# Own-row projections of a hybrid streaming encoder: split single passes in place of plain float32 weights

## The chip, the cores and the metric

One Trainium2 chip, all 8 cores, one program on each. The time is the device time of the slowest core in microseconds. Most executions agree within 0.3%, but the three timed runs of this kernel spread over 1%.

## What is computed

One layer of a streaming encoder for a prompt of 512 rows and a sample of 64 rows, model width 1024. All of it is float32:

```
proj = rmsnorm(x) @ w_in            # q k v, z, gates, b_x, b_gate, c_q c_f c_i c_g
x += concat[gated_delta(q,k,v) * silu(z), rg_lru(b_x) * gelu(b_gate),
            hgrn2(c_q,c_f,c_i) * silu(c_g)] @ w_out
x += cross_attention(rmsnorm(x), mem_k, mem_v)      # 256 memory rows
x += (silu(gate) * val) @ w_down                    # after w_up and a width-3 causal conv
y  = rmsnorm(x)
```

It also returns the memory's keys and values (w_k, w_v) and the states of the mixers.

## The kernel before, in words

Seven cores share the prompt, one holds the sample. Every core runs the recurrences over its prefix, padded to L = 512 rows, but needs outputs for its own last W = 76 rows only. So the projections that a recurrence needs (k, v, b_x, c_f, c_i and the gate scalars) are made for all 512 rows, channels on partitions, and those that only the own rows need (q; bg_cq, which is b_gate with c_q; z; c_g) are made for the last N = 80 rows, rows on partitions, and turned afterwards by TensorE.

Weights come from DRAM in slots of 128x1024 float32 (`SLOTS`, line 94), through four buffers `raw` in this stage. A projection has 8 parts, one for each 128 of the model width; q, bg_cq and z have four slots of two parts with 512 columns, c_g two slots of four parts with 256 columns.

A slot in `SPLIT` (lines 118 to 126) is cut into a high part WH, a copy that ScalarE rounds to fp32r (`split_weights`, line 1710), and a low part WL, the difference that GpSimd takes (`split_low`, line 2086). There are three buffers for such pairs ahead of w_out. The normed input lies in the same form, XH and XL. A part is then three matmuls in single passes, high by high, high by low and low by high (lines 839 to 855). Before the change this holds for the full-row projections, for w_k and w_v (two row tiles, so six matmuls to a part) and for later weights, but not for q, bg_cq, z and c_g: these use plain float32, the raw slot and XO = XH + XL for the 80 rows (line 863), which GpSimd adds up in `own` (line 2162).

All engines follow one list that `schedule` writes (line 198), each taking its own items from it in order. SP loads the slots in order; a raw buffer is free when its slot's matmuls are done, or, for a slot that is split, when its low part is done (`released`, line 555). A slot's split is placed behind the last part of an earlier slot (`SPLIT_AFTER`, line 139): the later of the slot that used the same pair of buffers and the one four slots before.

The core of the list is the gated-delta rule: 4 tiles of 128 rows, two head pairs p, 19 phases each (`gdn_phases`, line 175): rows, decay, mask, L, turn, then T and X for six levels of the inverse, vnew, o. A phase goes round TensorE, ScalarE, VectorE and GpSimd. GpSimd's share is the diagonals of the next tile (line 2208), the mask (line 2212) and the level blocks (line 2199), made two levels ahead. The inverse of a tile is begun on VectorE (lines 1549 to 1562). Between phases stand the HGRN2 steps and a list `fill` of projection parts: c_i, q, bg_cq, z, c_g, w_k, w_v. The loop in lines 286 to 304 hands out fill items so that the cost given keeps step with the weight of the phases passed:

```
while f < len(fill) and given * steps < step * whole:
    out += [fill[f]] if fill[f] else []
    given += cost(fill[f])
    f += 1
```

`cost` is 1 for a part, with `FILL_COST` for some kinds, and 0.1 for other items. `hg_prep` (steps 2 to 4) turns c_f and c_i into the decay and its running sums on VectorE (scan at line 1512) and ScalarE. `mem_split` cuts the memory rows for w_k into XH and XL.

Of the kernel before, what the change touches and what calls it, by code (L numbers as in the profile page):

```python
# [5 lines left out]
F32 = mybir.dt.float32  # L6
# [19 lines left out]
P = 128  # L26
# [56 lines left out]

NARROW = ("gates", "k", "v", "b_x", "c_f", "c_i")
OUTS = [("gates", 0)] + [("b_x", i) for i in range(2)] + [("k", i) for i in range(4)] + [("v", i) for i in range(4)]
OUTS += [(kind, i) for kind in ("c_f", "c_i") for i in range(2)] + [("q", 0), ("bg_cq", 0), ("z", 0), ("c_g", 0)]
# [31 lines left out]
def splits(n):  # L118

    kind = OUTS[SLOTS[n][0]][0]  # L120
    return kind in NARROW or kind in ("w_k", "w_v", "down") or kind == "up" and n % 5 in UP_SPLIT and n < UP_PLAIN

# [71 lines left out]
KEPT = 3  # L194
FILL_COST = {"w_k": 1.5, "w_v": 1.5, "c_g": 0.5}


def schedule():
# [3 lines left out]
    def parts(kind, i=0):  # L202

        g = G_OF[(kind, i)]
        got, low = [], []
        for n in range(FIRST_SLOT[g], LAST_SLOT[g] + 1):
            for k in range(K_OF[kind]):
                got += [("part", g, n, k)] + low
                low = []
            for m in [m for m in SPLIT if SPLIT_AFTER.get(m) == n]:  # L210

                if OUTS[SLOTS[m][0]][0] in ("w_k", "w_v"):
                    low += [(x, m, piece, 2) for piece in range(2) for x in ("w", "low")]
                else:
                    got += [("w", m, 0, 1), ("low", m, 0, 1)]
        return got + low
# [22 lines left out]
    got = parts("b_x", 0)  # L239
    out += got[:6] + [("norm",)] + got[6:8] + [("params",), ("exps",)] + got[8:] + [("post", 0), ("post", 1), ("own",)]  # L240

# [17 lines left out]

    q, bg, z, cg, wk = parts("q"), parts("bg_cq"), parts("z"), parts("c_g"), parts("w_k", 0)  # L260
    g, take = G_OF[("q", 0)], [[("take", G_OF[(kind, 0)])] for kind in ("bg_cq", "z", "c_g")]
    fill += q[:2] + [("mem_split", 0)] + q[2:4] + [("mem_split", 1)] + q[4:6] + [("mem_split", 2)] + q[6:]
    fill += turned("q")[0] + [("mem_split", 3)] + bg[:2] + [("turn", g)] + bg[2:4] + [("tap", g, 0)] + bg[4:5] + [("tap", g, 1)] + bg[5:6]
    fill += [("tap", g, 2)] + bg[6:7] + [("tap", g, 3)] + bg[7:] + turned("bg_cq")[0]
    fill += z[:2] + turned("bg_cq")[1][:1] + take[0] + z[2:3] + [("post", g)] + turned("bg_cq")[1][1:] + z[3:5] + [("l2sq", 4), ("rg_y",)] + z[5:]
    fill += turned("z")[0] + cg[:4] + turned("z")[1][:1] + cg[4:] + turned("c_g")[0] + wk[:2] + turned("c_g")[1][:1] + wk[2:4] + take[1] + take[2]
    fill += turned("z")[1][1:] + turned("c_g")[1][1:] + wk[4:6] + [("l2", 4)] + wk[6:] + [("post", G_OF[("w_k", 0)])]
    fill += narrow("w_k", 1) + narrow("w_v", 0) + parts("w_v", 1)
# [6 lines left out]
    def cost(x):  # L275
        return FILL_COST.get(OUTS[x[1]][0], 1) if x and x[0] == "part" else 0.3 if x is None else 0.1

# [33 lines left out]
    out += wo[2:] + [("mix_out",), ("late",)]  # L311
    def cut(items, *at):

        got, n = [[]], 0
        for x in items:
            if len(got) <= len(at) and n == at[len(got) - 1] and x[0] == "part":
                got.append([])
            n += x[0] == "part"
            got[-1].append(x)
        return got  # L320


    a, b = cut(parts("w_out", 1), 2)
# [32 lines left out]
def build(nc, x, cache_mem_k, cache_mem_v, state_a_conv, state_a_S, state_b_conv, state_b_h, state_c_S,  # L356
# [5 lines left out]
    with ctx:  # L362
# [34 lines left out]

        XO = sb("XO", [P, KC, N])
        Kn = sb("Kn", [P, 2, D])
# [122 lines left out]
        def operand(kind, kk):  # L522

            if kind == "w_out":
                m, x, t = kk // 2, kk % 2, slice(WIN, P)
                return (qT4[:, x, t], qT4[:, 2 + x, t], gateT[:, x, N - W:N], cqT[:, x, t])[m]
            if kind in LATE:
                return (qT if kind == "w_o" else xw)[:, kk, :]
            return XO[:, kk, :]

# [70 lines left out]
        norm_dve = Steps(sem("norm_dve"), [(0, ["rec", "diag"])])  # L601
        own_pool = Steps(sem("own_pool"), [(0, ["own"])])

# [194 lines left out]
        def _(pe):  # L798
# [3 lines left out]
            def part(g, n, k):  # L802
# [5 lines left out]
                if begins:  # L808
                    if g == 0:
                        pe.wait_ge(*start_dve.at(0, "mix"))  # L810
                    if kind == "q":
                        pe.wait_ge(*own_pool.at(0, "own"))
                    if PREV[g] is not None and not (kind in ("w_k", "w_v") and g > G_WK):

                        pe.wait_ge(*freed(PREV[g], BANK[g]))
                    if g == G_WK:
                        pe.wait_ge(*mem_act.at(KC, "hi"))
# [888 lines left out]
        def _(act):  # L1706
# [16 lines left out]
            def mem_split(x):  # L1723

                act.wait_ge(slot_done, LAST_SLOT[G_OF[("c_i", 1)]] + 1)
                act.wait_ge(*own_pool.at(0, "own"))
                two = slice(2 * x, 2 * x + 2)
# [349 lines left out]
        def _(pool):  # L2077
# [83 lines left out]

            def own():

                pool.wait_ge(*feed_dve.at(0, f"lo{KC - 1}"))
                pool.tensor_tensor(XO[:], XH[:, :, N0:L].bitcast(F32), XL[:, :, N0:L].bitcast(F32), ALU.add).then_inc(*own_pool.did(0, "own"))

            def post(g):
# [82 lines left out]
            def last():  # L2250
# [5 lines left out]
            handlers = {"last": last, "start": start, "consts": consts, "post": post,  # L2256
                        "store_states": store_states, "own": own, "rg": rg, "gdn": gdn, "hg": hg, "low": split_low, "mem_split": mem_split, "late": late}
            for what, *args in SCHED:
# [81 lines left out]
```

## Time and profile before

| what | us |
|---|---|
| median of 3 runs | 512.07 (507.72 to 512.84) |
| the profiled execution | 504.95 |
| its span on the slowest core (core 7) | 503.2 |
| spans of the 8 cores | 495.2 to 503.2 |
| TensorE busy in the span | 450.5 (90%) |
| VectorE, ScalarE, GpSimd busy | 289.0, 236.3, 253.0 |

The mean granted TensorE clock is between 0.969 and 0.982 of full speed on all cores. Matmul records overlap, since matmuls are pipelined: the time from one start to the next tells what a matmul takes, and the chain of waits shows it without the overlap. The engines are written PE (TensorE matmuls), PEld (its weight loads), DVE (VectorE), ACT (ScalarE), POOL (GpSimd) and SP (SyncE).

### The profile page before, as it was taken

How to read it: one execution, taken by the hardware profiler on the slowest of the kernel's cores; microseconds unless marked ns; L12 is line 12 of the kernel's file. 1: busy time of each engine (PE TensorE's matmuls, PEld its weight loads, DVE VectorE, ACT ScalarE, POOL GpSimd, SP SyncE). 2: the span in 40 equal slices, each digit the busy share in tenths (PEclk: the TensorE clock that was granted, in tenths of full speed). 3: DMA queues.
4: the chain of work that ended last, by engine and by line, in shares of the span. 5: the costliest groups of instructions: out<-in, count | busy, mean ns of one | idle time of the engine just before them, and what ended most of it. 6: DMA issues, size and time to landing. Idle time of an engine off the chain costs nothing.

```text
span 503.2 us, 6320 instructions; the slowest of 8 cores (495.2 to 503.2 us)
## 1 busy us (share of the span) xinstructions
PE 450.5 (90%) x2134; PEld 306.9 (61%) x2134; DVE 289.0 (57%) x590; ACT 236.3 (47%) x408; POOL 253.0 (50%) x228
## 2 busy tenths in 40 slices
PE   3999959989979999878996899999999999998983
PEld 3576747858857568657875888534545555554541
DVE  1379999997444736565569333311233556556884
ACT  2826656865334384354333333424236543535652
POOL 1645827844343327457456762200066777748732
PEclk9999979999979999999999899999999999999998
DMA  7369621220023532422114221299998799698900
GB/s 203 105 190 279 201 85 42 85 83 1 1 60 111 172 120 85 167 83 86 43 42 169 80 88 53 76 338 312 340 322 303 246 322 301 221 322 290 333 0 24
DMA packets 25895, 80.30 MB, mean 160 GB/s; under 512 B 3902, under 2 KB 6901, under 8 KB 25863
## 3 DMA queue, kind: packets, MB, share of 16 engines
q1 hardware_dynamic: 24977, 77.13, 46.9%
q0 software_dynamic: 800, 2.74, 1.6%
q8 instruction: 17, 0.28, 0.2%
q14 instruction: 15, 0.12, 0.1%
q10 hardware_dynamic: 86, 0.03, 0.0%
HBM read 77.09 MB, written 2.80 MB: 159 GB/s over the span
## 4 chain that ended last, share of the span: by engine, by line
PE 50%; DVE 32%; issue 7%; ACT 6%; DMA 3%; POOL 1%; SPq 0%; DVEq 0%; ACTq 0%
PE pg L800 34%; PE pm L800 11%; DVE t_kvT L1279 5%; DMA t_kvT<-in_x_dram 2%; DVE t_uv L1323 2%; DVE t_WL L1227 2%; DVE t_xbT L1279 2%; DVE t_more_WL L1227 2%; DVE t_kvT L1274 1%; ACT L1708 1%; DVE t_pre_m L1265 1%; PE pm L1042 1%; DVE t_uv L1316 1%; DVE t_ug L1316 1%; ACT t_WH L1708 1%
## 5 line engine op out<-in xcount | busy, mean ns | idle before, releaser
L2092 POOL TENSOR_TENSOR t_WL<-t_raw,t_WH 128x512 fp32r<-128x512 f32 (+2 forms) x57 | 101.8, 1797 | 121.6 <-ACT t_WH L1708 121.3
L800 PE MATMUL pm<-t_tmp 128*128 128x128 f32 x344 | 53.6, 283 | 4.5 <-ACT t_tmp L1708 2.4
L1708 ACT ACTIVATE t_WH<-t_raw 128x512 fp32r<-128x512 f32 (+2 forms) x59 | 46.3, 806 | 23.3 <-PE pg L800 13.7
L800 PEld LDWEIGHTS pm<-t_tmp 128*128 128x128 f32 x344 | 48.2, 196 | 14.0 <-issue 7.8
L800 PE MATMUL pg<-t_XH,t_WH 128*128 128x512 f32 (+1 forms) x120 | 53.0, 441 | 0.5 <-issue 0.5
L1708 ACT ACTIVATE t_tmp<-pm 128x512 f32<-128x512 f32 (+1 forms) x52 | 27.5, 530 | 53.3 <-PE pm L1042 36.3
L800 PE MATMUL pg<-t_XL,t_WH 128*128 128x512 f32 (+1 forms) x120 | 48.6, 405 | 0.0
L800 PE MATMUL pg<-t_XH,t_WL 128*128 128x512 f32 (+1 forms) x120 | 48.2, 402 | 0.0
L2199 POOL TENSOR_TENSOR t_tmp<-t_tmp,t_lev 128x256 f32<-128x256 f32 x40 | 30.5, 771 | 24.5 <-PE pm L1042 10.4
L1708 ACT ACT_TABLE_LOAD x27 | 34.6, 1283 | 1.9 <-PEq L2324 1.4
L800 PE MATMUL pg<-t_WH,t_XH 128*128 128x512 f32 x64 | 28.8, 450 | 4.4 <-DVE t_Kn L1242 3.2
L1569 DVE SCALAR_TENSOR_TENSOR t_tmp<-pm,t_tmp 128x256 f32<-128x256 f32 x32 | 13.5, 423 | 31.9 <-PE pm L800 31.7
L800 PE MATMUL pg<-t_raw,t_XO 128*80 128x512 f32 (+1 forms) x64 | 30.1, 560 | 0.0
L1279 DVE SCALAR_TENSOR_TENSOR t_kvT<-t_pre_m,t_par,t_kvT 128x512 f32<-128x512 f32 x24 | 29.1, 1213 | 0.9
L800 PEld LDWEIGHTS pg<-t_XH,t_WH 128*128 128x128 f32 (+1 forms) x120 | 22.7, 189 | 7.1 <-issue 1.6
L800 PEld LDWEIGHTS pg<-t_XH,t_WL 128*128 128x128 f32 (+1 forms) x120 | 22.6, 188 | 6.4 <-issue 0.3
L800 PEld LDWEIGHTS pg<-t_XL,t_WH 128*128 128x128 f32 (+1 forms) x120 | 22.7, 189 | 5.8 <-issue 1.2
L1708 ACT ACTIVATE t_tmp<-pg 128x512 f32<-128x512 f32 (+1 forms) x24 | 11.7, 489 | 30.3 <-PE pg L800 16.6
L800 PE MATMUL pg<-t_WL,t_XH 128*128 128x512 f32 x64 | 25.8, 403 | 0.0
L800 PE MATMUL pg<-t_WH,t_XL 128*128 128x512 f32 x64 | 25.5, 399 | 0.0
L2092 POOL TENSOR_TENSOR t_WL<-t_last_raw,t_WH 128x1024 fp32r<-128x1024 f32 x9 | 22.0, 2460 | 5.5 <-ACT t_WH L1708 5.5
L1318 DVE TENSOR_SCALAR t_ug<-pg,t_par 128x74 f32<-128x74 f32 x22 | 6.8, 349 | 26.8 <-PE pg L800 26.8
(364 smaller groups left out, 1027.3 us busy)
## 6 DMA issues: line engine op xcount, KB each, us to landing
t_raw<-in_weights_dram SPq DMA_DIRECT2D x76, 512.0 KB, 5.0
t_more_raw<-in_weights_dram SPq DMA_DIRECT2D x30, 512.0 KB, 5.9
t_last_raw<-in_weights_dram SPq DMA_DIRECT2D x28, 512.0 KB, 6.4
t_kvT<-in_x_dram SPq DMA_DIRECT2D x4, 512.0 KB, 8.8
t_tmp<-in_mem_prompt_dram SPq DMA_DIRECT2D x1, 1024.0 KB, 11.2
t_Kn<-in_cache_mem_k_dram SPq DMA_DIRECT2D x1, 1024.0 KB, 12.0
t_Vn<-in_cache_mem_v_dram SPq DMA_DIRECT2D x1, 1024.0 KB, 14.0
out_dram<-t_Kn POOLq DMA_DIRECT2D x1, 1024.0 KB, 6.9
```

The lines of the kernel that those rows point to most:

```text
L800: return pe.matmul(out, lhsT, rhs, start=start, stop=stop)
L1042: q = pe.transpose(half_of(level_banks(p, l)[0], 1)[:, h, :], T(2)[:, h, :], ident[:])
L1227: v.tensor_tensor(low_of(n), buffer(n), high_of(n).bitcast(F32), ALU.subtract).then_inc(w_low["dve"], 1)
L1265: v.tensor_tensor(pre[:, PRE:PRE + L], ps, R[:], ALU.mult).then_inc(*post_dve.did(g, "evac"))
L1279: v.scalar_tensor_tensor(acc, pre[:, j:j + L], par[:, wcol[j]:wcol[j] + 1], acc, ALU.mult, ALU.add).then_inc(*post_dve.did(g, f"tap{j}"))
L1316: q = v.scalar_tensor_tensor(o, x_, w, o, ALU.mult, ALU.add)
L1318: q = v.tensor_scalar(o, x_, w, col("f_b", ch), ALU.mult, ALU.add)
L1323: v.tensor_tensor(o, ug[:, i % 2], o, ALU.mult).then_inc(*post_dve.did(g, "prod"))
L1569: v.scalar_tensor_tensor(T(2), Rx, -1.0, T(2), ALU.mult, ALU.add).then_inc(*did(f"X{l}"))
L1708: return act.activation(out, in_, fn, **kw)
L2092: q = pool.tensor_tensor(low_of(n)[:, m], buffer(n)[:, m], high_of(n)[:, m].bitcast(F32), ALU.subtract)
L2199: pool.tensor_tensor(level_block(p, l), T(10), over(lev[:, l, :], 2), ALU.mult).then_inc(*mine.did(c, f"B{l}"))
```

## The change

q, bg_cq, z and c_g join the kinds whose slots are split, in two pieces as w_k's and w_v's. Their parts become three matmuls each, with the last 80 rows of XH and XL as the stationary side. XO, the step `own` and the waits for it go. The fill's costs change, splits cost nothing in it, and the fill around these projections is cut anew by parts, since the lists now hold splits too; the silu steps of z and c_g move behind `l2`.

```
+OWN_KINDS = ("q", "bg_cq", "z", "c_g")
+IN_TWO = OWN_KINDS + ("w_k", "w_v")
...
-    return kind in NARROW or kind in ("w_k", "w_v", "down") or kind == "up" and n % 5 in UP_SPLIT and n < UP_PLAIN
+    return kind in NARROW or kind in IN_TWO or kind == "down" or kind == "up" and n % 5 in UP_SPLIT and n < UP_PLAIN
...
-FILL_COST = {"w_k": 1.5, "w_v": 1.5, "c_g": 0.5}
+FILL_COST = {"w_k": 1.5, "w_v": 1.5, "q": 0.8, "bg_cq": 0.8, "z": 0.8, "c_g": 0.4}
...
-                if OUTS[SLOTS[m][0]][0] in ("w_k", "w_v"):
+                if OUTS[SLOTS[m][0]][0] in IN_TWO:
                     low += [(x, m, piece, 2) for piece in range(2) for x in ("w", "low")]
...
-    out += got[:6] + [("norm",)] + got[6:8] + [("params",), ("exps",)] + got[8:] + [("post", 0), ("post", 1), ("own",)]
+    out += got[:6] + [("norm",)] + got[6:8] + [("params",), ("exps",)] + got[8:] + [("post", 0), ("post", 1)]
...
-    q, bg, z, cg, wk = parts("q"), parts("bg_cq"), parts("z"), parts("c_g"), parts("w_k", 0)
+    q, bg = cut(parts("q"), 2, 4, 6), cut(parts("bg_cq"), 2, 4, 5, 6, 7)
+    z, cg, wk = cut(parts("z"), 2, 3, 5), cut(parts("c_g"), 4), cut(parts("w_k", 0), 2, 4, 6)
...
-    fill += turned("z")[0] + cg[:4] + turned("z")[1][:1] + cg[4:] + turned("c_g")[0] + wk[:2] + turned("c_g")[1][:1] + wk[2:4] + take[1] + take[2]
-    fill += turned("z")[1][1:] + turned("c_g")[1][1:] + wk[4:6] + [("l2", 4)] + wk[6:] + [("post", G_OF[("w_k", 0)])]
...
+    fill += turned("z")[0] + cg[0] + turned("z")[1][:1] + cg[1] + turned("c_g")[0] + wk[0] + turned("c_g")[1][:1] + take[1] + take[2]
+    fill += wk[1] + [("l2", 4)] + turned("z")[1][1:] + turned("c_g")[1][1:] + wk[2] + wk[3] + [("post", G_OF[("w_k", 0)])]
...
-        return FILL_COST.get(OUTS[x[1]][0], 1) if x and x[0] == "part" else 0.3 if x is None else 0.1
+        return FILL_COST.get(OUTS[x[1]][0], 1) if x and x[0] == "part" else 0.3 if x is None else 0.0 if x[0] in ("w", "low") else 0.1
...
-                    if kind == "q":
-                        pe.wait_ge(*own_pool.at(0, "own"))
...
+                elif kind in OWN_KINDS:
+                    o, own_t = bank(BANK[g])[0:N, 0:COLS[kind]], slice(N0, L)
+                    mm(o, XH[:, kk, own_t], wh, begins, False)
+                    mm(o, XH[:, kk, own_t], wl, False, False)
+                    q = mm(o, XL[:, kk, own_t], wh, False, ends)
...
-            def own():
-
-                pool.wait_ge(*feed_dve.at(0, f"lo{KC - 1}"))
-                pool.tensor_tensor(XO[:], XH[:, :, N0:L].bitcast(F32), XL[:, :, N0:L].bitcast(F32), ALU.add).then_inc(*own_pool.did(0, "own"))
```

`cut`, which splits a list ahead of given parts, is the function that stood further down in `schedule`, moved up.

## Rows read from the trace of the kernel before

**Rows 1.** Busy time of each engine in five stretches, core 7.

```profile
core 7: us, PE busy (x) PEld busy (x) DVE busy (x) ACT busy (x) POOL busy (x), PEclk, DMA share, GB/s
...
26.00:112.00 86.00, 78.12 (x326) 59.01 (x324) 80.51 (x120) 51.85 (x78) 52.83 (x52) 0.95 0.45 140
...
152.00:177.00 25.00, 24.52 (x132) 15.83 (x130) 16.32 (x51) 8.84 (x22) 8.83 (x10) 1.00 0.44 141
177.00:199.00 22.00, 20.93 (x140) 16.40 (x139) 8.99 (x24) 14.72 (x28) 11.66 (x14) 1.00 0.31 104
...
216.00:240.00 24.00, 19.26 (x113) 15.59 (x111) 14.58 (x27) 10.91 (x21) 15.66 (x19) 1.00 0.27 88
240.00:280.00 40.00, 33.23 (x188) 27.86 (x189) 29.38 (x57) 13.56 (x29) 23.43 (x25) 0.98 0.26 89
```

**Rows 2.** Waits of TensorE in 200 to 280 us: total, times, longest.

```profile
PE pg L800 <- DVE t_Kn L1242: 3.2, 2, 1.9
PE pg L1030 <- DVE t_tmp L1561: 2.7, 2, 2.5
PE pm L1030 <- DVE t_tmp L1561: 2.0, 1, 2.0
PE pm L800 <- POOL t_tmp L2199: 1.7, 1, 1.7
PE pm L800 <- ACT t_tmp L1708: 1.4, 2, 1.1
```

**Rows 3.** Groups of TensorE's instructions by form: the plain projections.

```profile
L800 PE MATMUL pg<-t_raw,t_XO 128*80 128x512 f32 x48 | 25.3, 621 | 0.0
...
L800 PE MATMUL pg<-t_raw,t_XO 128*80 128x256 f32 x16 | 4.8, 379 | 0.0
```

**Rows 4.** The chain of waits (start, us, what): parts of c_i, bg_cq, c_g.

```profile
122.53 0.71 PE pg L800 x3
...
170.08 0.86 PE pg L800 x2
...
199.63 0.43 PE pg L800 x2
```

**Rows 5.** GpSimd's timeline; the chain of waits at the same taps.

```profile
34.93 2.02 POOL L2165 TENSOR_TENSOR t_XO<-t_XH,t_XL 128x640 f32<-128x640 f32 x1
...
35.55 1.95 DVE t_xbT L1279
...
40.38 0.76 DVE t_xbT L1279
```

**Rows 6.** Timelines of ScalarE and GpSimd: one w_k slot's split.

```profile
187.94 1.14 ACT L1708 ACTIVATE t_WH<-t_raw 128x512 fp32r<-128x512 f32 x2
...
189.12 2.50 POOL L2092 TENSOR_TENSOR t_WL<-t_raw,t_WH 128x512 fp32r<-128x512 f32 x2
```

**Rows 7.** Timelines of GpSimd and TensorE: the first mask, the first tile's inverse.

```profile
113.26 0.73 POOL L2212 TENSOR_TENSOR t_tmp<-t_tmp,t_upto_m 128x256 f32<-128x256 f32 x1 [6.64 <-ACT t_tmp L1708]
...
122.09 0.44 PE L1030 MATMUL pg<-t_ident,t_tmp 128*128 128x128 f32 x2 [0.25 <-DVE t_tmp L1561]
```

**Rows 8.** Timelines of VectorE and TensorE, and the chain of waits, near 140 us.

```profile
138.18 3.71 DVE L1512 TENSOR_TENSOR_SCAN t_cbT<-t_ones,t_cbT 128x128 f32<-128x128 f32 x8
...
142.36 1.19 PE L800 MATMUL pg<-t_tmp 128*128 128x128 f32 x4 [3.21 <-DVE t_tmp L1569]
...
143.98 1.71 PE pg L800 x2
```

**Rows 9.** Timelines of GpSimd and VectorE: one operation with and without a split beside it.

```profile
212.20 1.52 POOL L2092 TENSOR_TENSOR t_WL<-t_raw,t_WH 128x512 fp32r<-128x512 f32 x1 [1.56 <-ACT t_WH L1708]
...
212.61 1.40 DVE L1561 TENSOR_TENSOR t_tmp<-t_ident,t_tmp 128x256 f32<-128x256 f32 x1
...
220.80 0.43 DVE L1561 TENSOR_TENSOR t_tmp<-t_ident,t_tmp 128x256 f32<-128x256 f32 x1
```

**Rows 10.** ScalarE's timeline: w_k's second split.

```profile
191.94 1.15 ACT L1708 ACTIVATE t_WH<-t_raw 128x512 fp32r<-128x512 f32 x2 [2.49 <-DMA t_raw<-in_weights_dram]
```

**Rows 11.** ScalarE's timeline: one of three table loads in 212 to 218 us.

```profile
212.14 1.28 ACT L1708 ACT_TABLE_LOAD   x1
```

More of the change, by code:

```diff
@@ L258, in schedule, with cut @@
     fill += narrow("c_i", 0) + [("hg_prep", 3)] + narrow("c_i", 1) + [("hg_prep", 4)]
-    q, bg, z, cg, wk = parts("q"), parts("bg_cq"), parts("z"), parts("c_g"), parts("w_k", 0)
-    g, take = G_OF[("q", 0)], [[("take", G_OF[(kind, 0)])] for kind in ("bg_cq", "z", "c_g")]
[L262 to L265, printed above, removed]
-    fill += turned("z")[0] + cg[:4] + turned("z")[1][:1] + cg[4:] + turned("c_g")[0] + wk[:2] + turned("c_g")[1][:1] + wk[2:4] + take[1] + take[2]
-    fill += turned("z")[1][1:] + turned("c_g")[1][1:] + wk[4:6] + [("l2", 4)] + wk[6:] + [("post", G_OF[("w_k", 0)])]
+    def cut(items, *at):
+        got, n = [[]], 0
+        for x in items:
+            if len(got) <= len(at) and n == at[len(got) - 1] and x[0] == "part":
+                got.append([])
+            n += x[0] == "part"
+            got[-1].append(x)
+        return got
+    q, bg = cut(parts("q"), 2, 4, 6), cut(parts("bg_cq"), 2, 4, 5, 6, 7)
+    z, cg, wk = cut(parts("z"), 2, 3, 5), cut(parts("c_g"), 4), cut(parts("w_k", 0), 2, 4, 6)
+    g, take = G_OF[("q", 0)], [[("take", G_OF[(kind, 0)])] for kind in ("bg_cq", "z", "c_g")]
+    fill += q[0] + [("mem_split", 0)] + q[1] + [("mem_split", 1)] + q[2] + [("mem_split", 2)] + q[3]
+    fill += turned("q")[0] + [("mem_split", 3)] + bg[0] + [("turn", g)] + bg[1] + [("tap", g, 0)] + bg[2] + [("tap", g, 1)] + bg[3]
+    fill += [("tap", g, 2)] + bg[4] + [("tap", g, 3)] + bg[5] + turned("bg_cq")[0]
+    fill += z[0] + turned("bg_cq")[1][:1] + take[0] + z[1] + [("post", g)] + turned("bg_cq")[1][1:] + z[2] + [("l2sq", 4), ("rg_y",)] + z[3]
+    fill += turned("z")[0] + cg[0] + turned("z")[1][:1] + cg[1] + turned("c_g")[0] + wk[0] + turned("c_g")[1][:1] + take[1] + take[2]
+    fill += wk[1] + [("l2", 4)] + turned("z")[1][1:] + turned("c_g")[1][1:] + wk[2] + wk[3] + [("post", G_OF[("w_k", 0)])]
     fill += narrow("w_k", 1) + narrow("w_v", 0) + parts("w_v", 1)
@@ L311, in schedule @@
     out += wo[2:] + [("mix_out",), ("late",)]
[L312 to L320, printed above, removed]
     a, b = cut(parts("w_out", 1), 2)
@@ L396, in build @@
         memT = sb("memT", [P, KC, N_MEM])
-        XO = sb("XO", [P, KC, N])
         Kn = sb("Kn", [P, 2, D])
@@ L528, in operand @@
                 return (qT if kind == "w_o" else xw)[:, kk, :]
-            return XO[:, kk, :]
+            raise KeyError(kind)
         def turn_bank(g):
@@ L601, in build @@
         norm_dve = Steps(sem("norm_dve"), [(0, ["rec", "diag"])])
-        own_pool = Steps(sem("own_pool"), [(0, ["own"])])
         after_dve = {"up": [x + str(j) for x in ("gate", "val") for j in range(3)] + ["prod", "lo"]}
@@ L1725, in mem_split @@
                 act.wait_ge(slot_done, LAST_SLOT[G_OF[("c_i", 1)]] + 1)
-                act.wait_ge(*own_pool.at(0, "own"))
                 two = slice(2 * x, 2 * x + 2)
@@ L2256, in _ @@
             handlers = {"last": last, "start": start, "consts": consts, "post": post,
-                        "store_states": store_states, "own": own, "rg": rg, "gdn": gdn, "hg": hg, "low": split_low, "mem_split": mem_split, "late": late}
+                        "store_states": store_states, "rg": rg, "gdn": gdn, "hg": hg, "low": split_low, "mem_split": mem_split, "late": late}
             for what, *args in SCHED:
```

## The prediction

> **What bounds the kernel now.** I read the stretches first, because one share over the whole span mixes stages with different limits [rows 1]. In 26 to 112 us VectorE is busy 80.5 of 86 us: it sets the pace while k, v and b_x are projected. From 112 us on the gated-delta chain runs, with projection parts laid between its steps. The four projections of the change run from 135 to 201 us. There TensorE is the bound: 24.5 of 25 us in 152 to 177 and 20.9 of 22 us in 177 to 199. In the next stretches the same chain runs, but the parts between its steps are those of w_k and w_v, whose weights are already split by ScalarE and GpSimd; there TensorE is busy 19.3 of 24 and 33.2 of 40 us. This is the nearest picture that the trace has of what the change makes of 135 to 201 us: cheaper matmuls, and a chain that has to share ScalarE and GpSimd with the splits.
>
> Next the waits of TensorE there, in 200 to 280 us [rows 2]: 3.2 us for w_k's evacuation, which the own projections don't have; 4.7 us (2.7 and 2.0) for the step of VectorE that closes a tile's mask; 1.7 us for a GpSimd block and 1.4 us for ScalarE copies. The last three are what splits beside a chain may cost.
>
> **The matmuls.** The plain projections are 48 records of 512 columns and 16 of 256, two to a part: 24 parts and 8 parts [rows 3]. On the chain a part of 512 columns takes 0.86 us and one of 256 takes 0.43; three single passes of 512 columns over split weights take 0.71 [rows 4]. So 24 x (0.86 - 0.71) = 3.6 us go. A single pass of 256 columns is not in the trace. If it takes half of 0.71 / 3, a part falls from 0.43 to 0.36, -0.6 us for eight; if it takes as long as one of 512, a part rises to 0.71, +2.2 us. I take the lower end less a little, -0.4, since two-record parts of 256 do take half of those of 512. Sum: -4.0 us (-4.2 to -1.4), all of it where TensorE is the bound.
>
> **XO goes.** Its sum took GpSimd 2.02 us at 34.9 us, beside a conv tap of VectorE that took 1.95 us where the same tap takes 0.76 a little later [rows 5]. VectorE bounds that stage, so I count 1.0 of the 1.2 us: -1.0 (-1.2 to 0). TensorE's wait for XO before q ends 100 us before it is needed and is worth nothing.
>
> **The splits.** Fourteen slots (four each of q, bg_cq and z, two of c_g) are now split in two pieces each. One slot costs ScalarE 1.14 us and GpSimd 2.50 us [rows 6]: 14 x 1.14 = 16 us and 14 x 2.50 = 35 us, none of it free of the chain, since both engines work in order and hold its copies, masks and blocks. A slot's split is placed after the last part of the slot three earlier. That is two slots, some four parts, ahead of its use, so I expect no wait of TensorE for the low part itself. Going through the planner's loop (lines 286 to 304) by its costs, the fill's total falls from 97.3 to 85.3 against the same 158.4 of steps; the c_i parts come one to two half phases later, the own parts are closer together, and from the third tile on the order is nearly the old one. By phase the first split (slot 15) falls behind c_f, before the chain's first mask; slots 16 and 17 in its first tile; 18 to 28 between the first tile's v_new and the second tile's fourth level.
>
> Slot 15: it stands in ScalarE's queue ahead of the second sigmoid and the chain's first copy, and its 2.50 us on GpSimd end about 114.5 us, where the first mask now starts at 113.26 [rows 7]. TensorE was already 0.25 us late behind that chain at 122 us, so I count +1.0 (0 to 1.4).
>
> Slot 17: its low part meets the scans of hg_prep, on VectorE from 138.2 us for 3.7 us. Behind them TensorE waits 3.21 us, and then a part takes 1.71 us instead of 0.86: the granted clock is at the 1.2 of the two levels [rows 8]. The wait stays, since the scans stay; they may take longer. I count +1.0 (-1, if the later place fits better, to +4).
>
> Second tile: VectorE's operations with two inputs from SBUF are slowed beside a split. One takes 1.40 us where it starts 0.4 us behind GpSimd's piece, and 0.43 without [rows 9]. The second tile's mask and inverse have eight such operations, four for each head pair, and now slots 20 to 25 beside them. Half of them hit would be 4 us on VectorE, and the 4.7 us that TensorE waited at this step [rows 2] are of that size, with the last tile's longer mask among them. I take half, the rest covered by the parts that lie in between: +2.0 (0 to 8). The Trainium skill's GPSIMD Engine Reference (1. Specifications) says that GpSimd shares its SBUF interfaces with VectorE and contends with VectorE instructions that have two SBUF inputs. These rows agree; taken for every one of the eight, with no cover, it would make the sum 6 us worse, which is the third rival below.
>
> ScalarE's copies between levels stand behind pieces: the 1.4 us of waits in 200 to 280 us [rows 2], with some ten splits, give +1.5 for ten closer together (0 to 4). GpSimd's level blocks and masks stand behind 2.5 us of pieces: 1.7 us there, at a GpSimd share of 65 and 59% in its two later stretches [rows 1, 2]. Here 20.5 us of 47 (152 to 199) hold two w_k splits already; the planner's order puts ten more there: 20.5 + 10 x 2.50 = 45.5 of 47, or 97%. I take half as much again as there, +2.5 (0 to 10, the second rival).
>
> **The loads.** A buffer of raw is now free after the low part, three slots earlier. Before, w_k's second split stopped ScalarE for 2.49 us, waiting for its load [rows 10]; TensorE had parts to do for most of it, so I take a third: -0.8 (-2.5 to 0). The diff issues no other DMA and moves none past another on SP's queue.
>
> **What else moves.** The q norm's logarithm and exponential now come ahead of the silu of z and c_g, with w_k's parts around them. Each change of function costs ScalarE a table load of 1.28 us [rows 11], three before; the new order may need one more or one less, with w_k's parts as cover. I count 0 (-1.3 to +1.3).
>
> **The sum.** -4.0 - 1.0 + 1.0 + 1.0 + 2.0 + 1.5 + 2.5 - 0.8 + 0 = +2.2 us. The profiled execution took 504.95 us, 503.2 of span and 1.75 around it; it would take 507.2. It lies 7.1 us below the median of the runs, so I add the difference to the median: 512.07 + 2.2 = 514.3 us. In 152 to 199 us the stretch would go from 47 to about 50 us, with GpSimd 91% busy. About 1% (5 us) is what a measurement of this kernel can tell from no change.
>
> **Rivals.** First, the splits hide. For it: ScalarE is half idle and GpSimd more than half in 152 to 199 us, blocks are made two levels ahead of use, and behind GpSimd and ScalarE's copies TensorE waited only 3.1 us in 200 to 280 us [rows 2]. Against it: the 97%. Then -4.0 - 1.0 - 0.8 = -5.8: 506.3 us.
>
> Second, GpSimd becomes the bound of the second tile. It works in order, and a mask that waits for ScalarE stops the splits behind it. The best shares that the trace has beside a chain are 65% and 61% [rows 1]; 45.5 us of work at 80%, between these and full, take 57 us, 10 more than now: 522 us. It decides as soon as GpSimd can't be held over 91%.
>
> Third, the collisions of VectorE and GpSimd count in full: eight times 1.0 instead of 2.0, 6 more than the forecast: 520 us. Against it: TensorE has parts to do meanwhile.
>
> **How the numbers follow.** Forecast 0.42, the splits hide 0.32, GpSimd the bound 0.18, collisions in full 0.08. The forecast's own range is 509 to 518, from half of each open cost to half as much again. Faster by over 1% needs the first rival nearly whole: 0.22 of its 0.32, and 0.02 of the forecast: 0.24. Slower: 0.08 of the forecast, 0.16 of the second rival, 0.08 of the third: 0.32. Within 1%: 0.44. The range reaches to the first rival's middle and just past it, and to the second's: 505 to 522.
>
> **What would show it.** The three-pass parts at 0.7 us each, and no GpSimd sum at 35 us. GpSimd at 85 to 95% between the first tile's v_new and the second's last level, with TensorE below 90% there (now 98 and 95%). Waits of TensorE behind level blocks, copies and the inverse's first two operations, some 5 us together. The first mask at about 114.5 us. The stall at 139 us still there, with the low clock after it. ScalarE no longer waiting for a load near 190 us. I am wrong if TensorE stays over 95% in that stretch (first rival), or if it falls under 80% with GpSimd over 90% busy (second).

## The result and the profile after

The changed kernel took 516.43 us (median of 4 runs, 515.23 to 518.59) beside 510.44 us of the kernel before (507.72 to 512.84). The ratio, 1.0175 with a 95% interval of 1.0109 to 1.0241, goes by the fast executions alone (means 517.2 and 508.3 us), and even in these cores 4 to 7 of the changed kernel had a granted clock of 0.94 to 0.96, where the second comparison has 0.96 to 0.97. That second comparison, 10 runs beside 19 of the kernel before, gave 1.0099 (1.0062 to 1.0136, the last experiment below) and is the better measure. Both intervals lie above 1, and they overlap at 1.1 to 1.4%, some 6 us: the change made the kernel about 1% slower. The forecast was +2.2 us, 0.4%, below both intervals.

To see where the time went I cut the span at the first transposition that TensorE makes in each of the four tiles; the fourth stretch ends where w_out begins. Busy time of each engine in the four stretches of core 0, first the changed kernel:

```profile
core 0: us, PE busy (x) PEld busy (x) DVE busy (x) ACT busy (x) POOL busy (x), PEclk, DMA share, GB/s
107.80:154.60 46.80, 40.67 (x231) 33.30 (x232) 27.60 (x53) 22.76 (x43) 26.35 (x27) 0.89 0.12 39
154.60:207.70 53.10, 44.82 (x299) 37.04 (x297) 31.65 (x71) 34.42 (x72) 48.42 (x46) 0.97 0.37 123
207.70:259.00 51.30, 47.75 (x272) 39.96 (x273) 30.10 (x70) 24.98 (x46) 29.35 (x35) 0.97 0.20 66
259.00:325.30 66.30, 58.79 (x340) 48.58 (x340) 35.64 (x73) 27.18 (x58) 35.32 (x38) 0.97 0.28 93
```

and the kernel before, cut in the same way:

```profile
107.50:150.50 43.00, 39.60 (x234) 31.70 (x235) 24.07 (x54) 18.85 (x34) 16.39 (x20) 0.96 0.12 38
150.50:197.50 47.00, 44.96 (x264) 32.11 (x263) 24.79 (x74) 24.96 (x54) 22.09 (x26) 1.00 0.39 124
197.50:250.60 53.10, 47.24 (x273) 38.65 (x272) 31.13 (x67) 23.32 (x43) 29.02 (x33) 1.00 0.24 83
250.60:316.10 65.50, 56.84 (x339) 47.28 (x338) 34.95 (x71) 26.43 (x57) 35.27 (x38) 1.00 0.28 91
```

The first tile is 3.8 us longer, the second 6.1, the third 1.8 shorter. Core 0 was quick in the first tile before: the mean of the eight cores goes from 44.5, 47.1 and 53.1 us to 46.6, 53.2 and 51.1, so 2.1 and 6.1 longer and 2.0 shorter. In the second, GpSimd goes from 22.1 of 47 to 48.4 of 53.1 us (91%), TensorE from 96% to 84%. One column is easily passed over: VectorE has three instructions fewer there and is busy 6.9 us longer.

The parts became as short as forecast. The chain of waits (core 4) has three passes of 512 columns of an own-row part and then of 256:

```profile
156.66 0.69 PE pg L800 x3
...
198.73 0.36 PE pg L800 x3
```

Waits of TensorE in the second tile (core 0), which answer to those forecast from [rows 2]:

```profile
PE pg L1033 <- DVE t_tmp L1564: 3.5, 1, 3.5
PE pm L1033 <- DVE t_tmp L1564: 1.2, 1, 1.2
PE pm L800 <- ACT t_tmp L1711: 1.2, 1, 1.2
PE pg L800 <- ACT t_NS L1711: 1.0, 1, 1.0
PE pg L800 <- ACT t_tmp L1711: 0.7, 1, 0.7
PE pg L800 <- ACT t_rows_q L1711: 0.6, 1, 0.6
```

More than half is the wait for the operation that closes the mask (L1564, L1561 before). What is late behind it stands in GpSimd's timeline and, below it, in VectorE's (core 0; start, duration, line, operation):

```profile
158.80 0.73 POOL L2209 TENSOR_TENSOR t_tmp<-t_tmp,t_upto_m 128x256 f32<-128x256 f32 x1
159.97 5.19 POOL L2094 TENSOR_TENSOR t_WL<-t_raw,t_WH 128x512 fp32r<-128x512 f32 x4 [0.44 <-ACT t_WH L1711]
165.12 1.47 POOL L2101 TENSOR_TENSOR t_XL<-t_memT,t_XH 128x512 fp32r<-128x512 f32 x1
166.55 0.92 POOL L2209 TENSOR_TENSOR t_tmp<-t_tmp,t_upto_m 128x256 f32<-128x256 f32 x1
```

```profile
161.47 2.53 DVE L1546 TENSOR_SCALAR t_tmp<-t_tmp,t_gv 128x128 f32<-128x128 f32 x2
163.92 0.41 DVE L1556 TENSOR_TENSOR t_tmp<-pm,t_tmp 128x256 f32<-128x256 f32 x1
164.37 1.07 DVE L1562 TENSOR_TENSOR t_tmp<-t_tmp,t_lev 128x256 f32<-128x256 f32 x1
165.48 1.40 DVE L1564 TENSOR_TENSOR t_tmp<-t_ident,t_tmp 128x256 f32<-128x256 f32 x1
166.80 0.95 DVE L1565 TENSOR_TENSOR t_tmp<-t_tmp,t_lev 128x256 f32<-128x256 f32 x1
167.67 1.52 DVE L1552 TENSOR_TENSOR t_tmp<-t_tmp 128x256 f32<-128x256 f32 x1
```

Two readings offer themselves. The second mask stands in GpSimd's queue behind four low pieces and a piece of the memory's rows, 6.6 us. But beside these pieces VectorE's own steps, those that read SBUF alone, take 0.95 to 1.52 us where [rows 9] has 0.43 for one; the step with an operand in PSUM (`pm`, L1556) keeps its 0.41. SBUF is the on-chip memory in which the tiles lie, PSUM the one that TensorE writes its results to (`pm`, `pg`). The slowed steps end about 0.3 us behind the ends of GpSimd's pieces: L1562 at 165.44, L1564 at 166.88 and L1565 at 167.75, beside pieces that end near 165.1, 166.6 and 167.4. The experiments have to tell a queue from a collision.

The first tile shows the same. The two lines of VectorE and of TensorE that answer to [rows 8]:

```profile
139.87 6.44 DVE L1515 TENSOR_TENSOR_SCAN t_cbT<-t_ones,t_cbT 128x128 f32<-128x128 f32 x8
```

```profile
146.77 1.19 PE L800 MATMUL pm<-t_tmp 128*128 128x128 f32 x4 [4.75 <-DVE t_tmp L1572]
```

GpSimd subtracts slot 17's low parts from 138.94 us on, for 3.4 us, and two diagonals and a piece of the memory's rows follow without a gap until 145.1; the eight scans beside them take 6.44 us instead of 3.71, and TensorE stops for 4.75 us instead of 3.21. The 3.71 were not undisturbed either: a piece of the memory's rows lay beside them, from 138.74 to 140.04 us on core 7. The granted clock of that tile is 0.89 on core 0, before 0.96; on core 4 it is 0.93 and 0.92, so it is not read as an effect.

### The profile page after: what moved, and what is told of

The parts are those of the page before. It is cut to its first block, busy times and chain, and to the rows that moved or that the text cites. A ratio compares the mean times of both kernels' runs of the same rounds, so it can differ in the third digit from the quotient of the medians.

```text
span 514.3 us, 6450 instructions; the slowest of 8 cores (502.8 to 514.3 us)
## 1 busy us (share of the span) xinstructions
PE 456.6 (89%) x2166; PEld 317.2 (62%) x2166; DVE 294.8 (57%) x590; ACT 252.1 (49%) x437; POOL 288.1 (56%) x255
## 4 chain that ended last, share of the span: by engine, by line
PE 55%; DVE 21%; ACT 8%; issue 7%; DMA 4%; POOL 3%; SPq 1%; DVEq 0%; ACTq 0%
PE pg L800 40%; PE pm L800 11%; DMA t_tmp<-in_mem_prompt_dram 2%; ACT t_WH L1711 2%; POOL t_WL L2094 2%; DMA t_raw<-in_weights_dram 2%; DVE t_uv L1326 2%; DVE t_WL L1230 2%; DVE t_kvT L1282 2%; DVE t_more_WL L1230 1%; ACT L1711 1%; PE pm L1045 1%; DVE t_tmp L1546 1%; DVE t_cbT L1515 1%; DVE t_uv L1319 1%
## 5 line engine op out<-in xcount | busy, mean ns | idle before, releaser
L2094 POOL TENSOR_TENSOR t_WL<-t_raw,t_WH 128x512 fp32r<-128x512 f32 (+2 forms) x85 | 138.9, 1652 | 142.7 <-ACT t_WH L1711 142.5
L1711 ACT ACTIVATE t_WH<-t_raw 128x512 fp32r<-128x512 f32 (+2 forms) x87 | 62.0, 747 | 24.2 <-PE pg L800 15.4
L800 PE MATMUL pm<-t_tmp 128*128 128x128 f32 x344 | 54.7, 287 | 9.8 <-DVE t_tmp L1572 4.9
L800 PEld LDWEIGHTS pm<-t_tmp 128*128 128x128 f32 x344 | 49.2, 199 | 16.2 <-issue 8.8
L800 PE MATMUL pg<-t_WH,t_XH 128*128 128x512 f32 (+2 forms) x96 | 44.3, 462 | 5.0 <-DVE t_Kn L1245 3.4
L800 PE MATMUL pg<-t_WL,t_XH 128*128 128x512 f32 (+2 forms) x96 | 38.2, 398 | 0.0
L800 PE MATMUL pg<-t_WH,t_XL 128*128 128x512 f32 (+2 forms) x96 | 38.1, 397 | 0.0
L1282 DVE SCALAR_TENSOR_TENSOR t_kvT<-t_pre_m,t_par,t_kvT 128x512 f32<-128x512 f32 x24 | 32.2, 1342 | 0.9
L2094 POOL TENSOR_TENSOR t_WL<-t_last_raw,t_WH 128x1024 fp32r<-128x1024 f32 x9 | 22.1, 2460 | 5.3 <-ACT t_WH L1711 5.2
L800 PEld LDWEIGHTS pg<-t_WH,t_XH 128*128 128x128 f32 (+1 forms) x96 | 17.6, 184 | 9.0 <-issue 5.9
```

Of the source, the lines that this page charges most:

```text
L800: return pe.matmul(out, lhsT, rhs, start=start, stop=stop)
L1282: v.scalar_tensor_tensor(acc, pre[:, j:j + L], par[:, wcol[j]:wcol[j] + 1], acc, ALU.mult, ALU.add).then_inc(*post_dve.did(g, f"tap{j}"))
L1711: return act.activation(out, in_, fn, **kw)
L2094: q = pool.tensor_tensor(low_of(n)[:, m], buffer(n)[:, m], high_of(n)[:, m].bitcast(F32), ALU.subtract)
```

## The experiments

Tile durations of core 0 (cut as above) and ratios to the kernel before; four kernels ran beside each other in each of three groups, e1 to e4, e5 to e8, e9 to e12.

| kernel | tiles 1 to 4, us | VectorE, GpSimd busy in tile 2 | ratio (95%) |
|---|---|---|---|
| before | 43.0, 47.0, 53.1, 65.5 | 24.8, 22.1 | 1 |
| changed | 46.8, 53.1, 51.3, 66.3 | 31.7, 48.4 | 1.0175 (1.0109 to 1.0241) |
| e1_no_low | 41.4, 47.4, 49.7, 67.5 | 21.7, 22.5 | 0.9892 (0.9856 to 0.9928) |
| e2_passes_only | 41.9, 46.4, 53.1, 67.1 | 25.1, 22.1 | 0.9959 (0.9921 to 0.9996) |
| e3_splits_only | 46.5, 56.5, 51.3, 67.5 | 31.8, 48.2 | 1.0178 (1.0121 to 1.0236) |
| e4_low_dve | 46.5, 53.8, 51.3, 67.5 | 36.6, 23.8 | 1.0169 (1.0099 to 1.0238) |
| e5_mask_first | 45.9, 52.5, 51.4, 67.6 | 31.3, 48.6 | 1.0077 (1.0049 to 1.0105) |
| e6_first_tile | 43.4, 55.5, 49.7, 67.5 | 32.8, 51.7 | 1.0085 (1.0053 to 1.0118) |
| e7_both | 42.7, 56.2, 51.3, 66.3 | 35.0, 51.5 | 1.0058 (1.0029 to 1.0086) |
| e8_low_short | 43.7, 47.0, 49.7, 66.3 | 21.3, 26.9 | 0.9912 (0.9871 to 0.9953) |
| e9_fill | 43.6, 47.3, 49.7, 66.3 | 21.6, 36.0 | 0.9893 (0.9824 to 0.9963) |
| e10_z_cg | 40.9, 49.2, 51.3, 67.5 | 25.4, 38.1 | 0.9888 (0.9814 to 0.9962) |
| e11_low_half | 44.5, 48.6, 51.3, 66.3 | 23.6, 37.5 | 0.9945 (0.9914 to 0.9976) |
| e12_after | 45.8, 54.2, 49.7, 67.5 | 31.6, 48.8 | 1.0099 (1.0062 to 1.0136) |

Steps of 1.6 us in the third tile, between 49.7 and 51.3, go with the granted clock (1.00 and 0.97), as do those of 1.2 in the fourth, between 66.3 and 67.5 (0.97 to 1.00, and 0.95); they are not read as effects. The 53.1 of the kernel before and of e2 are at 1.00.

**Taking parts of the change away.** e1: no low parts of the own slots on GpSimd, the second pass takes the high part again.

```
 def split_low(n, piece, pieces):
-    if n in LOW_BY_DVE:
+    if n in LOW_BY_DVE or is_own(n):
         return
...
-    mm(o, XH[:, kk, own_t], wl, False, False)
+    mm(o, XH[:, kk, own_t], wh, False, False)
```

> The changed kernel without the low parts of the fourteen own slots: GpSimd does not subtract for them, and the second pass takes the high part again, so TensorE and ScalarE do the same work and the weights' low parts are left out. Theory (GpSimd's 35 us of low parts, in its queue ahead of masks and beside VectorE, are the loss): the second tile falls from 53 to about 46 us, the first by 2 to 3, and the time comes below the kernel before, 504 to 508 us. Rival (ScalarE's 16 us of copies, or the new order of the fill, are the loss): 513 to 517 us, the second tile over 50.

e2: the kernel before, with three passes over one rounded tile in place of the own weights, which it leaves out; no splits, XO still made.

```
...
+    o, own_t, wr = bank(BANK[g])[0:N, 0:COLS[kind]], slice(N0, L), WZ[:, 0:COLS[kind]]
+    mm(o, XH[:, kk, own_t], wr, begins, False)
+    mm(o, XH[:, kk, own_t], wr, False, False)
+    q = mm(o, XL[:, kk, own_t], wr, False, ends)
```

> The kernel before, its own-row parts in three single passes over one rounded tile in place of the weights, so nothing is split and the projections of q, gates, z and c_g are not the reference's. It tells what the matmuls alone are worth. Theory (TensorE bounds the second tile): 4 us less than the kernel before, 505 to 508 us. Rival (the chain sets the pace and parts are only cover): within 1.5 us of the kernel before.

e3: the changed kernel with its splits, but plain float32 parts over the raw slot and XO. An own slot's raw buffer then stays taken until its matmuls are done.

```
...
-    mm(o, XH[:, kk, own_t], wh, begins, False)
-    mm(o, XH[:, kk, own_t], wl, False, False)
-    q = mm(o, XL[:, kk, own_t], wh, False, ends)
+    q = mm(o, operand(kind, kk), by_k(buffer(n), kind)[:, k, :], begins, ends)
```

> The changed kernel with its own-row matmuls undone: the splits of the fourteen slots and the new order stay, but the parts are plain float32 over the raw slot and XO, with its sum on GpSimd back. Theory (GpSimd sets the pace of the second tile, TensorE has room): like the changed kernel, 515 to 519 us, tile 2 at 53 to 54 us. Rival (TensorE still counts in full there): 4 us and the XO sum more, 520 to 522 us.

e4: the own slots' low parts on VectorE instead of GpSimd.

```
-LOW_BY_DVE = [n for n in SPLIT if n >= _down + HL + MORE_HL - 1 and n % 3 and n - _down not in (6, 7)]
+LOW_BY_DVE = [n for n in SPLIT if OUTS[SLOTS[n][0]][0] in OWN_KINDS or n >= _down + HL + MORE_HL - 1 and n % 3 and n - _down not in (6, 7)]
...
```

> The changed kernel with the fourteen low parts taken by VectorE (28 pieces of about 0.6 us, 17 us in all) in place of GpSimd. Theory (GpSimd's queue is the loss): GpSimd falls back to 22 of 47 us in the second tile, VectorE rises by some 10 us there, and the time is 506 to 512 us. Rival (VectorE's steps are the sore point, whoever takes the low parts): 515 us or more.

Busy time in the second tile of core 0 in e1, e2, e3 and e4:

```profile
151.62:199.06 47.44, 43.21 (x300) 36.11 (x298) 21.71 (x71) 34.35 (x72) 22.49 (x26) 1.00 0.41 134
```

```profile
150.23:196.62 46.39, 41.89 (x289) 34.73 (x288) 25.14 (x74) 24.89 (x54) 22.12 (x26) 1.00 0.39 127
```

```profile
154.28:210.74 56.46, 49.26 (x274) 34.57 (x272) 31.78 (x71) 34.30 (x72) 48.17 (x46) 0.94 0.35 116
```

```profile
154.43:208.20 53.77, 45.59 (x300) 36.89 (x298) 36.63 (x91) 34.21 (x72) 23.83 (x27) 0.97 0.35 117
```

e1 is 1.1% faster than the kernel before: GpSimd's low parts alone make the change a loss. Its line holds the finding in small: the same 71 instructions of VectorE are busy 21.7 us here and 31.7 in the changed kernel. e2 says what the matmuls are worth by themselves: 0.41% of 505 us, 2.1 us (0.2 to 4.0), between the 4 us and the 1.5 us that I had set against each other. In its tile 2 TensorE is busy 3.1 us less than before, and the tile is 0.6 shorter, since TensorE now waits more: above all 1.6 us for the operation that closes the mask, 0.3 before:

```profile
PE pg L1036 <- DVE t_tmp L1567: 1.6, 1, 1.6
```

e3's tile 2 is 3.1 us longer than the changed kernel's in the mean of the eight cores (56.3 and 53.2), nearer to the rival than to the theory, though TensorE is busy 49.3 of 56.5 us on core 0 and not full. So there, late as the chain is, the shorter parts count for more than in e2. The whole time says the same beside e12's 1.0099, but not beside 1.0175. e4 was to help if GpSimd were the sore point. It didn't: GpSimd is at 23.8 us again, but VectorE has 20 subtracts more, each pair of 1.28 us in the queue that the chain's own steps stand in, and the tile takes 53.8 us.

**Moving the low parts in GpSimd's queue.** The chain of waits runs through the pieces ahead of the second mask, so I took the queue for the cause. e5: in GpSimd's list alone (`pool_order`), slots 20 and 21 and the memory rows' fourth piece stand behind the second mask.

```
...
-            for what, *args in SCHED:
+            for what, *args in pool_order(SCHED):
```

> The changed kernel with GpSimd's queue alone reordered in the second tile: the low parts of slots 20 and 21 and the memory keys' fourth piece stand behind the second mask instead of ahead of it. Theory A (the order of GpSimd's queue: what the chain waits for stands behind 7 us of subtracts): TensorE's 3.5 us wait for the inverse's first operations goes and the second tile falls from 53.1 to 48.5 to 49.6 us; whole time 4 us under the changed kernel, a ratio near 1.009 to the kernel before. Theory B (the load itself: 35 us more of subtracts on one engine, and what they slow beside them, wherever they stand): the second tile stays at 52 us or more and the ratio at 1.014 to 1.020.

e6: slot 15's low part stands behind the first tile's masks, slot 17's waits for the scans.

```
...
                 pool.wait_ge(w_high, high_ready(n, piece))
+                if n == 17:
+                    pool.wait_ge(*hgp_dve.at(1, f"b1_{TILES - 1}"))
```

> The changed kernel with the first tile's GpSimd work alone moved: the low part of slot 15 stands behind both masks of the first tile, and that of slot 17 waits until the scans are through. Theory A: the scans come back from 6.45 to about 3.7 us, TensorE's stall for them from 4.8 to about 3.2 us, the first mask comes 2.5 us earlier, and the first tile takes about 44 us in place of 46.8; whole time 2 to 3 us less, ratio near 1.012. Theory B: what was moved only falls on later steps, the first tile stays at 46 to 47 us or the second grows by as much.

e7 has both moves.

> The moves of the two kernels before this one together. Theory A: their gains add, first tile about 44, second 48.5 to 49.6 us, a ratio of 1.000 to 1.008. Theory B: ratio as the changed kernel's, 1.014 to 1.020.

GpSimd and VectorE in e5, second tile of core 0 (it begins at 156.74 us):

```profile
163.15 0.79 POOL L2219 TENSOR_TENSOR t_tmp<-t_tmp,t_upto_m 128x256 f32<-128x256 f32 x1 [1.45 <-ACT t_tmp L1711]
163.90 5.33 POOL L2104 TENSOR_TENSOR t_WL<-t_raw,t_WH 128x512 fp32r<-128x512 f32 x4
```

```profile
166.71 1.39 DVE L1564 TENSOR_TENSOR t_tmp<-t_ident,t_tmp 128x256 f32<-128x256 f32 x1
168.01 1.50 DVE L1565 TENSOR_TENSOR t_tmp<-t_tmp,t_lev 128x256 f32<-128x256 f32 x1
169.44 1.52 DVE L1552 TENSOR_TENSOR t_tmp<-t_tmp 128x256 f32<-128x256 f32 x1
170.88 0.90 DVE L1339 TENSOR_SCALAR t_qT<-pg,t_par 128x76 f32<-128x76 f32 x4
...
173.65 0.83 DVE L1564 TENSOR_TENSOR t_tmp<-t_ident,t_tmp 128x256 f32<-128x256 f32 x1
```

The mask came 6.4 us into the tile instead of 12.0, as meant, and bought nothing: the second L1564 starts 16.9 us into the tile, in the changed kernel 16.7 (171.32). The pieces now lie beside VectorE's steps of the mask and the inverse and slow those. e6 shortens the first tile as theory A said, to 43.4 us, and lengthens the second to 55.5: together 99.0 us, in the changed kernel 99.9. Its scans tell what they take with GpSimd idle beside them (from 136.1 to 143.4 us):

```profile
140.64 2.63 DVE L1515 TENSOR_TENSOR_SCAN t_cbT<-t_ones,t_cbT 128x128 f32<-128x128 f32 x8
```

By their ratios alone the three reordered kernels (1.0058 to 1.0085) came as low as theory A had it or lower. But beside e12's 1.0099 they gain 0.1 to 0.4%, with overlapping intervals, and their first two tiles together take 99.2 to 99.7 us in the mean of the eight cores, e12's 100.1. Theory A fell. What counts is how much subtracting lies in these two tiles.

**Shortening the low parts.** e8: each low piece is cut to 16 columns; the other columns of the low parts are left out. The queue keeps its order and its waits.

```
+                if OUTS[SLOTS[n][0]][0] in OWN_KINDS:
+                    m = slice(m.start, m.start + 16)
                 q = pool.tensor_tensor(low_of(n)[:, m], buffer(n)[:, m], high_of(n)[:, m].bitcast(F32), ALU.subtract)
```

> The changed kernel with each low piece of the own rows' slots on GpSimd cut to its first 16 columns; the other columns of the low parts are left out. Every wait of GpSimd for a high part stays in the queue at its place, the 35 us of subtracting goes. Theory C (busy time of the subtracts, with what they slow on VectorE, is the cost): as the kernel without own low parts, first tile 41 to 43, second tile about 47.5 us, ratio 0.988 to 0.995. Theory D (the in-order waits for the high parts hold back the masks, however short the subtract): second tile 50 us or more, ratio over 1.003.

e11: the same with half the columns, `(m.start + m.stop) // 2`.

> The changed kernel with each low piece of the own rows' slots cut to the first half of its columns; the other half of the low parts is left out. A cost that goes by the time of the subtracts falls by half against the kernel with 16 columns: second tile 49.5 to 51 us, ratio 0.998 to 1.006. A cost with a threshold (GpSimd as a bound only near full) has gone: second tile 47 to 48.5 us, ratio 0.990 to 0.996.

e9: fills with zero in place of the subtracts, so that GpSimd is busy but reads nothing; the low parts are left out.

```
...
+                    for at in range(m.start, m.stop, 86):
+                        q = pool.memset(low_of(n)[:, at:min(at + 86, m.stop)].bitcast(F32), 0.0)
...
```

> The changed kernel with each low piece of the own rows' slots replaced, on GpSimd and at its place in the queue, by six fills with zero that together write the same columns and by the rows of the trace (0.53 us for 512 columns, 0.20 for 64) take 1.3 us as the subtract does; the low parts themselves are left out. GpSimd is as busy as in the changed kernel, but reads nothing. Theory E (the subtracts slow VectorE's two-input steps beside them, 21.7 to 31.7 us of busy time in the second tile, and that is the larger half of the cost): VectorE comes back to 22 to 24 us and the second tile to 48 to 50 us, ratio 0.993 to 1.003. Theory F (GpSimd's own time at 91% is the cost): the second tile stays at 52 us or more, ratio 1.008 or more.

Second tile of core 0 in e8, e11, e9 and, the full piece, e12:

```profile
150.71:197.72 47.01, 43.22 (x300) 36.13 (x298) 21.27 (x71) 34.24 (x72) 26.88 (x46) 1.00 0.40 132
```

```profile
152.79:201.36 48.57, 43.34 (x300) 36.11 (x298) 23.64 (x71) 34.34 (x72) 37.52 (x46) 1.00 0.40 132
```

```profile
150.16:197.48 47.32, 43.21 (x300) 36.11 (x298) 21.57 (x71) 34.33 (x72) 36.00 (x146) 1.00 0.42 133
```

```profile
156.62:210.81 54.19, 45.93 (x299) 38.04 (x297) 31.63 (x71) 34.43 (x72) 48.78 (x47) 0.94 0.38 123
```

e8 rules theory D out for the second tile: all waits for high parts are there, and it takes 47.0 us. In the first it takes 43.7 where e1 has 41.4, some of it with the granted clock (0.92 and 0.96), so there something of the queue may remain. e9's fills were shorter than I had worked out, 0.7 us for a piece (twelve in 1.39) instead of 1.3, so GpSimd was at 76% and not 91%. Its counterpart is thus e11, which has GpSimd as long busy: 36.0 with fills, 37.5 with half subtracts. VectorE is at 21.6 with the fills, as with nothing, and at 23.6 with the subtracts; the second tile at 47.3 and 48.6. VectorE's steps in e9, with fills of GpSimd from 156.86 to 158.35 us:

```profile
156.86 1.49 POOL L2096 MEMSET t_WL<- 128x86 f32 x12 [0.60 <-ACT t_WH L1711]
```

```profile
156.66 0.48 DVE L1546 TENSOR_SCALAR t_tmp<-t_tmp,t_gv 128x128 f32<-128x128 f32 x2
...
157.50 0.42 DVE L1562 TENSOR_TENSOR t_tmp<-t_tmp,t_lev 128x256 f32<-128x256 f32 x1
157.96 0.42 DVE L1564 TENSOR_TENSOR t_tmp<-t_ident,t_tmp 128x256 f32<-128x256 f32 x1
```

In the second tile a fill slows nothing; a subtract does (theory E, as far as GpSimd at 76% can show it). The price isn't even: from 16 columns to half the second tile grows by 1.6 us, from half to all by 5.6 (4.7 in the mean of the eight cores), some of that with the granted clock (0.94 against 1.00), and VectorE's busy time by 2.4 and 8.0. e11's 0.9945 lies where I had put a threshold in GpSimd's share, but half the columns also make each piece half as long. A step that is hit loses less then: the first L1564 of the tile takes 0.83 us in e11, with full pieces 1.40. By an estimate from this, half as many hits of half the length would leave a quarter of the price, and 2.4 of 10.4 us is about that. So this pair doesn't show a threshold.

**Half the change, and the change once more.** e10: z and c_g are split, q and bg_cq stay plain with XO.

```
-OWN_KINDS = ("q", "bg_cq", "z", "c_g")
+OWN_KINDS = ("z", "c_g")
...
-            raise KeyError(kind)
+            return XO[:, kk, :]
```

> Half of the change: z and c_g take high and low parts, q and the gates stay with plain float32 weights and the sum XO. 12 pieces of subtracts in place of 28, 16 of 32 parts with three passes. If price and gain both go by the number of pieces, about half of the changed kernel's loss is left: ratio 1.003 to 1.008, with a first tile as in the kernel before (43 to 44 us). If the loss comes mostly from q and the gates, whose subtracts lie in the first two tiles, the ratio is 0.995 to 1.002. If from z and c_g, 1.010 or more.

> The changed kernel itself once more, on the same chip and beside the same runs of the kernel before as the other kernels of this call, since the kernels with a reordered GpSimd queue were compared with it across calls. If the reordering bought nothing, as their tiles say, this comes out at a ratio of 1.006 to 1.012 here too; if it bought what the ratios say, 1.014 to 1.020.

First and second tile of core 0 in e10, and its scans:

```profile
109.36:150.29 40.93, 39.01 (x225) 30.14 (x225) 24.10 (x53) 18.72 (x34) 14.87 (x19) 0.96 0.09 27
150.29:199.46 49.17, 44.96 (x290) 34.45 (x288) 25.36 (x71) 30.25 (x64) 38.12 (x38) 1.00 0.42 146
```

```profile
140.19 3.76 DVE L1519 TENSOR_TENSOR_SCAN t_cbT<-t_ones,t_cbT 128x128 f32<-128x128 f32 x8
```

e10 is the version that beats both: 499.66 us, 0.9888 of the kernel before. That is below all three ranges that I had written down. Without q's and the gates' pieces the scans are back at 3.76 us, GpSimd stands at 78% of the second tile, and VectorE is busy 25.4 us instead of 31.6: against e1's 21.7, twelve pieces of full length cost it 3.7 us, where the changed kernel's twenty cost 9.9. So the price falls faster than the number of pieces here too; that they lie later in the tile may be part of it. How far the new order of the fill, which it keeps, shortens the first tile under the 43.0 of before was not taken apart. e12 puts the changed kernel at the upper part of what I expected if the moved pieces bought nothing.

## How the prediction fared, by its own steps

The measured 516.43 us lies in the range, 2.1 us above the 514.3 that it forecast. Some of that closeness is luck: the forecast was added to a median of 512.07, and the ratio goes by 508.3. It gave the direction and the place, and most of what to look for, but its sum of +2.2 us was too small, by some 3 us after the second comparison and 7 after the first. Its likeliest outcome, within 1% (0.44), and "slower" (0.32) meet just where the second comparison lies.

Three ratios take the sum apart, in us of 505: the passes alone (e2) -2.1; from there to e1 0.9892 / 0.9959, -3.4; from e1 to e12 1.0099 / 0.9892, +10.6. Together +5.1. The forecast had -4.0, -0.3 and +6.5 for the same three, so its errors partly cancel. The three have intervals of 2 to 3 us to either side, and the last is taken across two comparisons.

- **Matmuls, -4.0.** The duration of a part was right: 0.69 to 0.71 us (1.28 for one behind a stall), and 0.36 for c_g where both bounds had been open. The step that failed is "all of it where TensorE is the bound". TensorE at 96% had a chain right behind it; 3.1 us less work shortened the second tile by 0.6. Worth about 2, within the term's own range and with an interval of 0.2 to 4.0; in the changed kernel, by e3, the plain parts cost 3.1 us of the second tile.
- **XO -1.0, ScalarE's copies +1.5, loads -0.8**: -0.3 together, measured -3.4 in e1 against e2, which takes the new order and costs of the fill with it. The second tile is 1.0 us longer there, about as ScalarE's term said, and the third 3.4 shorter, both at a granted clock of 1.00 (2.8 in the mean of the eight cores); TensorE's 1.7 us for a GpSimd block [rows 2] are gone. ScalarE no longer waits for a load near 190 us [rows 10]. The single terms stay unseparated. XO's is not seen: on core 0 the step of VectorE beside its sum, 1.48 us, takes 0.17 without it, but the chain begins at 107.8 us, before at 107.5.
- **Slot 15, +1.0.** The first mask went from 113.26 [rows 7] to 114.22 us on core 7, as forecast, but TensorE's wait behind it stayed at 0.2 us, so the term is not seen. **Slot 17, +1.0.** This is the term that was sized worst. The stall stayed and grew, to 4.8 us from e1's 2.0, with the scans at 6.44. In the mean of the eight cores e12's first tile is 46.8 us and e1's 42.3: 4.5 us where these two terms had 2.0. "The scans stay" overlooked that their 3.7 us already held a collision: they take 2.63 alone (e6).
- **Collisions, +2.0, and GpSimd's blocks, +2.5.** With slots 15 and 17 they make 6.5; measured 10.6 (e12 against e1). The second tile has 5.8 of it (53.3 and 47.5 us in the mean of the eight cores) where these two terms had 4.5. I counted eight operations at 1.0 us, half of them hit, half covered. In fact VectorE lost 10 us in the second tile (21.7 to 31.7): the eight lost 5.7, the four TENSOR_SCALARs of the masks, which I had not counted, 3.4, and one product of the gate step (L1448) 1.1. GpSimd came out at 91%, as forecast, but by luck: 48.4 of 53.1 us, where the forecast had 45.5 of 50. TensorE's waits came to 8.2 us instead of "some 5".
- **The rivals.** The second said that GpSimd at 91% bounds the tile by its in-order queue. The share was there, TensorE did not fall under 80%, and taking the second mask out of the queue (e5) gained 0.6 us. The third, the collisions in full, named the mechanism; I gave it the least chance, on the ground that TensorE has parts to do meanwhile. But the mask's steps follow one upon the other in the rows above, so each collision adds to the same delay. The first, that the splits hide, is what e8 and e9 look like: 0.99.

What stays open: no load of GpSimd that reads nothing was as long as the subtracts, so at 91% the delay that comes of GpSimd being busy isn't separated from the collisions by a run. That the tile is no shorter with VectorE subtracting (e4) or with an early mask (e5) speaks for several paths of nearly the same length.

## What to carry to other kernels

Before giving an idle engine work beside a dependent chain, look whose steps it will run beside: here 35 us of subtracts on a half idle GpSimd cost 10.6 us, as far as the runs show mostly through VectorE's steps, and their order in the queue made no measurable difference. Count every step there that reads SBUF alone, not only those of the form already seen slowed. A conversion that loses as a whole may pay when half done: try the subset whose preparation keeps the shared engine well under full (78% here) instead of all or nothing. And a saving on an engine that is 96% busy is worth only the distance to the next chain, about 2 of 4 us here.

## What the runs showed of the hardware

Beside GpSimd's subtracts, VectorE's operations with both inputs in SBUF took 0.95 to 1.52 us instead of 0.42, eight scans 6.44 instead of 2.63, and two TENSOR_SCALARs, with one tensor from SBUF, 2.53 instead of 0.48. Those with an operand in PSUM stayed at 0.41, and beside fills the two-input ones at 0.42. A slowed step of 1.4 to 1.5 us is 1.0 to 1.1 us more than the step alone, most of one piece of GpSimd (1.3 us), and it ends 0.3 us behind a piece, as if it waited for the piece to end.

The rule that the prediction weighed against [rows 9] held beside the subtracts. The Trainium skill's "SBUF — State Buffer" (SBUF: two separate sides) puts it more narrowly: the pair of ports that GpSimd shares is held by one instruction to its end, against a two-input operation of VectorE only where GpSimd's instruction reads SBUF. The trace agrees (0.42 us beside fills, 1.40 beside subtracts). The Trainium skill's "VectorE: DVE Perf Modes" (Mode 2×_2P — use both read ports for one tensor) says that a float32 tensor_scalar from SBUF takes both read ports and one from PSUM can't; 2.53 us at L1546 and an unchanged 0.90 at L1339, which reads PSUM, agree.
